# Alternating wide and narrow products in the feed-forward up projection

**Profiler page.** How to read it: one execution, slowest core, us unless ns; L and a number is a source line. 1 busy time by engine, 2 the same in 40 slices (tenths; PEclk the granted TensorE clock), 3 DMA queues, 4 the chain that set the end, 5 groups by cost and what they waited for, 6 DMA issues and landing times.

```text
span 1165.4 us, 17898 instructions
## 1 busy us (share of the span) xinstructions
PE 1155.0 (99%) x6503; PEld 1009.2 (87%) x6503; DVE 889.6 (76%) x1241; ACT 662.5 (57%) x881; POOL 41.8 (4%) x41
## 2 busy tenths in 40 slices
PE   9999999999999999999999999999999999999997
PEld 9889988988888888888888888888888888888885
DVE  6877897797866779767777777776786777777777
ACT  6747664767554576554555546455544645454455
POOL 0000049000000000000000000000000000000000
PEclk9999999999999999999999999999999999999999
DMA  9986857535856457665857665675857666575751
GB/s 362 324 211 172 230 150 185 134 109 191 278 180 182 147 142 204 196 190 169 216 180 207 188 183 177 186 207 157 221 182 198 182 203 191 161 200 179 217 181 72
DMA packets 303524, 222.76 MB, mean 191 GB/s; under 512 B 11116, under 2 KB 263800, under 8 KB 302328
## 3 DMA queue, kind: packets, MB, share of 16 engines
q1 hardware_dynamic: 303048, 221.24, 64.7%
q10 hardware_dynamic: 432, 0.92, 0.2%
HBM read 220.03 MB, written 2.11 MB: 191 GB/s over the span
## 4 chain that ended last, share of the span: by engine, by line
PE 97%; DVE 2%; issue 0%; ACT 0%; DMA 0%; DVEq 0%; ACTq 0%
PE bank L1576 34%; PE bank L1582 18%; PE bank L1548 10%; PE bank L1549 10%; PE bank L1550 10%; PE bank L1551 2%; PE bank L1552 2%; PE bank L1553 2%; PE bank L1713 2%; PE bank L1663 1%; PE bank L1694 1%; PE bank L1605 1%; PE bank L1616 1%; PE bank L1614 1%; PE bank L1627 1%; PE bank L1673 1%
## 5 line engine op out<-in xcount | busy, mean ns | idle before, releaser
L931 DVE TENSOR_TENSOR lo<-raw,hi 128x2048 fp32r<-128x2048 f32 x195 | 446.6, 2291 | 113.7 <-ACT hi L468 105.5
L468 ACT CAST hi<-raw 128x2048 fp32r<-128x2048 f32 x194 | 369.8, 1912 | 99.6 <-PE bank L1550 88.8
L1576 PE MATMUL bank<-ux,hi 128*128 128x512 f32 x1760 | 422.4, 391 | 0.1
L1576 PEld LDWEIGHTS bank<-ux,hi 128*128 128x128 f32 x1760 | 323.9, 188 | 64.3 <-DVE ux L983 1.0
L1582 PEld LDWEIGHTS bank<-ux,lo 128*128 128x128 f32 x1760 | 225.6, 191 | 9.3 <-issue 0.9
L1582 PE MATMUL bank<-ux,lo 128*128 128x256 f32 x1760 | 230.1, 283 | 0.0
L1548 PE MATMUL bank<-hi,ch 128*128 128x512 f32 x462 | 180.7, 391 | 0.0
L1549 PE MATMUL bank<-lo,ch 128*128 128x512 f32 x462 | 179.5, 389 | 0.0
L1550 PE MATMUL bank<-hi,cl 128*128 128x512 f32 x462 | 179.4, 388 | 0.0
L885 ACT COPY arena<-bank 128x256 f32<-128x256 f32 x88 | 32.8, 372 | 194.9 <-PE bank L1582 194.9
L1454 DVE SCALAR_TENSOR_TENSOR arena<-arena,vecs 128x255 f32<-128x255 f32 (+1 forms) x176 | 85.1, 484 | 24.4 <-DVE arena L1454 3.6
(11 more groups left out here) (262 smaller groups left out, 1030.4 us busy)
## 6 DMA issues: line engine op xcount, KB each, us to landing
raw<-in_ffn_w_up_dram SPq DMA_DIRECT2D x88, 1024.0 KB, 5.8
raw<-in_ffn_w_down_dram SPq DMA_DIRECT2D x44, 1024.0 KB, 5.1
raw<-in_w_in_dram SPq DMA_DIRECT2D x28, 1024.0 KB, 5.8
raw<-in_w_out_dram SPq DMA_DIRECT2D x16, 1024.0 KB, 5.2
raw<-in_cross_wkv_dram SPq DMA_DIRECT2D x6, 1024.0 KB, 10.7
arena<-in_x_dram SPq DMA_DIRECT2D x4, 1024.0 KB, 9.9
raw<-in_cross_wq_dram SPq DMA_DIRECT2D x4, 1024.0 KB, 5.5
raw<-in_cross_wo_dram SPq DMA_DIRECT2D x4, 1024.0 KB, 5.1
```

The source lines that it names most:

```text
L468: a.mark(act.copy(hi[:, n % RING, :], raw[:, n % RING, :]), S("hi_ready"))
L931: d.mark(dve.tensor_tensor(lo[:, n % RING, :], raw[:, n % RING, :], hi[:, n % RING, :].bitcast(F32), ALU.subtract), S("lo_ready"))
L1576: pe.matmul(bank[b][:, :], hi[:, s, k * P:(k + 1) * P], ux[:, k, :, :].rearrange("p a b -> p (a b)"), start=(k == 0), stop=False)
```

**Starting point.**

| what | value |
|---|---|
| median of 3 executions | 1167.3 us (1167.2 to 1167.33) |
| profiled execution | 1167.21 us, span 1165.4 us |
| PE (TensorE matmul) busy | 1155.0 us, 99% |
| PEld (TensorE weight load) busy | 1009.2 us, 87% |
| DVE (VectorE) busy | 889.6 us, 76% |
| ACT (ScalarE) busy | 662.5 us, 57% |
| chain that ended last | PE 97%, DVE 2% |
| TensorE clock granted, from 500 to 1100 us | 1.00 |

**Task.**

```python
def conv_ffn(u, w_up, conv_w, conv_b, w_down):
    hdn = causal_dwconv(u @ w_up, conv_w, conv_b)   # w_up: 2048 x 11264
    g, val = jnp.split(hdn, 2, axis=-1)
    return (jax.nn.silu(g) * val) @ w_down          # w_down: 5632 x 2048

h = h + conv_ffn(rmsnorm(h, norm_ffn[l]), ffn_w_up[l], ffn_conv_w[l], ffn_conv_b[l], ffn_w_down[l])
```

**Change tried.** When `wide_product` is called with a group number `i`, that is for 86 of the 88 up tiles (not for the first two, which are done in parts), it now waits for `hi` and `lo` at the start, and then issues for each block k the wide product and at once the narrow one. Other callers keep the two passes.

```diff
                 pe.wait_ge(S("hi_ready").sem, turn + n + 1)
+                if i is not None:
+                    pe.wait_ge(S("lo_ready").sem, turn + n + 1)
+                    for k in range(KD):
+                        pe.matmul(bank[b][:, :], hi[:, s, k * P:(k + 1) * P], ux[:, k, :, :].rearrange("p a b -> p (a b)"),
+                                  start=(k == 0), stop=False)
+                        last = pe.matmul(bank[b][:, 0:T], lo[:, s, k * P:(k + 1) * P], uh[:, k, :], start=False, stop=(k == KD - 1))
+                    last.then_inc(done, 1)
+                    return
                 for k in range(*ks):
                     if lo_signal and k % 2 == 0:
                         pe.wait_ge(S(lo_signal).sem, k + 2)
```

**Forecast.** The prediction took TensorE's product spacing as the bound. An alternating tile summed to 5.54 us against 5.57 us, a difference taken as nothing, so it forecast 1167.3 us, no change, with a range of 1159 to 1194 us.

**Outcome.** The edit cost 0.95% of the run time.

The kernel became slower: 1178.56 us (median of 6 executions, 1177.54 to 1179.19) against 1167.34 us, a ratio of 1.0095 with a 95% interval of 1.0085 to 1.0105. The forecast was 1167.3 us and no change; 1178.56 us lies inside its range of 1159 to 1194 us, but the likeliest case was wrong by 11 us. The profiled execution took 1178.64 us, its span is 1176.8 us, 11.4 us more than before.

The account below looks back on a forecast made before the run.

Parts of the forecast that it names:

- What bounds the kernel: In the up projection, where the change acts: TensorE bounds the kernel, with practically no idle time; spacing of products counts, not duration.
- One pair costs the sum of two steady spacings: Alternating up tile: 16 x (0.227 + 0.119) = 5.54 us against 5.57 us now; at most 2.6 us, taken as nothing.
- The rival with a price of 0.02 us per return: Alternating tiles: each switch of width costs 0.02 us; 15 more returns per tile cost 26 us, giving 1193 us; slower 0.35.
- The way to faster, a narrow product with a shorter spacing: Alternating tiles: a narrow product's spacing shrinks once its own load is hidden; 0.01 us off each gives 14 us; faster 0.22.
- One exposed load per pair stays, so nothing changes: Alternating pairs: the narrow product's load hides under a wide one, the wide one's lies under a narrow; one short interval stays.
- The wait for the low half stays free: Front of each alternating tile: waiting there costs nothing, since the three-slot ring has the low half written some 6 us ahead.

**Why the prediction was wrong.**

**The main cause.** The change made the kernel 11.2 us slower (1178.56 us against 1167.34 us) because a TensorE stream in which 512 and 256 columns take turns runs at 353.3 ns a pair, 6.7 ns more than the two cost in streams of their own (226.7 + 120.0 ns). The 16 pairs of a tile take 5.65 us, and a tile took 5.563 us before. Ten groups of eight such tiles, each group 0.74 us longer (8 x 0.09 us, and the rest in the down projection), make 7.4 us; with the first alternating tile back in two passes, 7.7 us were all that was left (1174.99 us). The other 3.6 us are a one-off in that tile: a wait of 2.29 us for the low half of its weights and, in four of the six executions as far as their mean clock tells, a stretch at the lower clock behind it. With both products at 512 columns and everything else unchanged the pair took its 453.3 ns without loss, so it is the mix of widths, not the alternation of weights, the bank or the waits.

**What bounds the kernel: right.** TensorE had no idle time in the up projection before, and apart from the one wait of 2.29 us all of the loss shows as distance between its starts.

**"One pair costs the sum of two steady spacings": this step failed.** The prediction took 0.227 and 0.119 us from streams of one width, added them to 16 x 0.346 = 5.54 us for an alternating tile, and took the difference to the old tile as nothing. Measured were 5.65 us. In ten of the eleven groups a pair took 353.3 ns instead of 346.7, and with the second product widened to 384 columns 406.6 ns instead of 400.0. The two-pass tile itself already contained the clue, 5.563 us against 16 x 346.7 ns = 5.547 us, and the prediction had that 0.02 us in hand as its way to slower. That 1178.56 us still lies in its range is owed to the width of the range, which reached to 1194 us for the sake of that rival.

**The rival with a price of 0.02 us per return: the right sign, the wrong size.** It said that a wide pass behind narrow products costs 0.02 us more, at each of 15 more returns per tile, and gave 26 us. With four wide and four narrow products in turn each return did cost 16 ns (a tile of 5.61 us), but a return after one single narrow product costs 6.7 ns. In the kernel before, the 0.02 us are not paid at one spot: the first five wide products behind a narrow pass are spaced 0.23 to 0.24 us instead of 0.227. In the alternation only one wide product follows each return; it is spaced 237 ns, 10 ns more. The price of a return to a long wide pass was multiplied by 15, though it depends on the lengths of the runs around it. Which of the two runs decides, the narrow one before or the wide one behind, no run separates.

**The way to faster, a narrow product with a shorter spacing: it came, and was outweighed.** In the alternation a narrow product is spaced 117 ns instead of 120. Those 3 ns stand against the 10 ns of the wide one.

**"One exposed load per pair stays, so nothing changes": an argument that didn't bear.** The prediction held that alternation only moves the weight load that has a short product to hide behind. With 384 columns in the second product, far more room to hide a load, the loss stayed at 6.6 ns. With 128 columns the load does seem to bind: 340 ns where columns give 293.3. Counting 226.7 ns for the wide product leaves 113 ns for the short one, and in that trace the shortest distance between the starts of two loads is 108 ns. The Trainium skill, "TensorE: Matmul & The Clock Gate", section "LDWEIGHTS (loading the stationary operand)", gives the columns of the weight tile over 1.2 as its time in ns, which for 128 columns is an estimate of 107 ns. The 108 ns between two load starts agree, though the profile's own record of one load is longer, 188 ns, since the records overlap. The pairs with 384 columns show that the load alone doesn't explain the loss here.

**"The wait for the low half stays free": right for 85 tiles, wrong for the first.** The slack was read in the loop. In group 0 the first alternating tile's `lo` was finished only when the wide pass of the two-pass order was a good half through; that pass had hidden it, and now TensorE stood 2.29 us. In the profiled execution the granted clock then fell to 1.2 GHz, and five pairs took 0.64 to 0.69 us instead of 0.35: another 1.5 us. Putting this one tile back to two passes gave back 3.6 us of the 11.2. In the kernel whose narrow products went to the other half of the bank (1177.10 us) the same stall came without the fall of the clock. The executions of the changed kernel differ in the same way: two with a mean clock of 0.998 took 1177.54 and 1177.57 us, four with 0.996 or 0.997 took 1178.48 to 1179.19 us.

**What stays open.** In group 0 of the changed kernel, once the clock had risen again, pairs took 346.7 ns up to the end of the group; without that fall they took 353.3 ns in the same tiles (with the first tile back in two passes, and with the narrow products in the other half of the bank), and a product of 128 columns put in between moved a stream from 346.7 to 353.3 ns for good. With 384 columns in the second product the stall alone, at full clock, was followed by 413.3 ns a pair in group 0, and the later groups had 406.6 ns. So TensorE has at least two stable rhythms for this mix, and which one it runs depends on how it came in. What inside TensorE makes the two is not shown by any run; a way to enter the lossless one on purpose wasn't found or tried beyond the short product.

**What to carry to other kernels.**

Don't add spacings that were measured in uniform streams to price a mixed one: look for a place where the widths change, and take the price there only for runs as long as those around it. Keep products of equal width together in long runs. When a wait moves to the front of a tile, check the first tile as well as the steady ones: a stall of 2 us there can cost the clock on top (here 2.29 us, and then 1.5 us more).

**What was unexpected of the hardware.**

- The loss was the same with 256 and with 384 columns in the narrow product: 6.7 and 6.6 ns a pair, within the rounding of the rows.
- With 384 columns the rhythm also had two values: 406.6 ns in group 1, and in group 0, behind the stall, 413.3 ns, again 6.7 ns apart.
- All lasting distances of a pair in these runs (340, 346.7, 353.3, 406.7, 413.3 and 453.3 ns) are whole multiples of 6.67 ns, which is 16 cycles at 2.4 GHz. Why is not shown.
- At 1.2 GHz a pair of 512 and 256 columns took 0.64 us, which is 768 columns at one per cycle with nothing on top; at 2.4 GHz that would be 320 ns, and the best pair took 346.7 ns. The fixed 13.3 ns of each product (226.7 ns for 512 columns and 120.0 for 256, at 0.417 ns a column) is seen only at the higher clock.
- A pair of 512 and 128 columns took the same 0.64 us at 1.2 GHz, where 640 columns make 0.53 us. The shortest distance between two load starts was 210 ns there, and 108 ns at 2.4 GHz: the loads seem to set the floor, and it goes with the clock.
